# Routing and scattering each token tile inside the merge of a two-layer mixer/MoE block, and scaling gathered expert rows later in the key stage

### What is the reference?

```python
def _hier_moe(h, w_rg, b_rg, w_re, b_re, w_up, w_down):
    group_p = jax.nn.softmax((h @ w_rg + b_rg).astype(jnp.float32), axis=-1)
    g_w, g_idx = lax.top_k(group_p, 1)
    e_logits = (h @ w_re + b_re).astype(jnp.float32).reshape(*h.shape[:-1], N_GROUPS, EXPERTS_PER_GROUP)
    e_logits = jnp.take_along_axis(e_logits, g_idx[..., None], axis=-2)[..., 0, :]
    e_w, e_idx = lax.top_k(jax.nn.softmax(e_logits, axis=-1), TOP_K)
    e_w = e_w / jnp.sum(e_w, axis=-1, keepdims=True)
    expert_id = g_idx * EXPERTS_PER_GROUP + e_idx
    combine = jnp.sum(jax.nn.one_hot(expert_id, N_EXPERTS, dtype=jnp.float32) * (g_w * e_w)[..., None],
                      axis=-2).astype(h.dtype)
    gate, up = jnp.split(jnp.einsum('bld,edf->blef', h, w_up), 2, axis=-1)
    return jnp.einsum('blef,efd->bld', jax.nn.silu(gate) * up * combine[..., None], w_down)

# in each layer
    x = x + gate1 * _merge_groups((yA, yB, yC, yD), g_group_out, w_out)
    x = x + gate2 * _hier_moe(_modulate(_rms_norm(x, g_ffn_norm), shift2, scale2),
                              w_rg, b_rg, w_re, b_re, w_up, w_down)
```

### What does the change do?

- The router's choice, the ranks and the scatter of tile i-2 are made within merge turn i, each for one tile, with operations of 16 columns. A running threshold of rows for each expert carries from tile to tile: when a tile's count passes it, the expert gets the next free overflow block. The largest and second largest logits come from VectorE's `max` of eight.
- TensorE's order in a merge turn changes: the transposes of the expert input and the ranks now stand between the two halves of the output product, the logits of tile i-1 behind them. VectorE's order changes with it.
- GpSimd issues two scatters in each turn instead of all at the end. The weights of the rows and the list of overflow blocks are made after the last positions.
- In the key stage of layer 1, ScalarE scales the gathered row of tile i+2 at the end of turn i; before, it scaled that of tile i+3 right after the squares of tile i+1.

```diff
@@ -812,6 +817,13 @@
                         pool.wait_ge(m_yn, g)
                     rsqrt(mrs, mss, 4, 1.0 / GW).then_inc(m_rs, 1)
 
+                def scatter(t):
+
+                    pool.wait_ge(r_pos, fn(l, t) + 1)
+                    for a in range(2):
+                        pool.indirect_dma_start(out=hs, out_offset=bass.IndirectOffsetOnAxis(ap=posi[:, t, a:a + 1], axis=0),
+                                                in_=hTf[:, t, :], in_offset=None).then_inc(sc_done, 16)
+
                 g0 = fn(l, tl[0])
                 merge_rs(g0)
                 merge_rs(g0 + 1)
@@ -823,12 +835,10 @@
                     rsqrt(frs, fss, 1, 1.0 / D).then_inc(f_rs, 1)
                     if i + 2 < n:
                         merge_rs(g + 2)
-
-                pool.wait_ge(r_pos, l + 1)
-                for t in full(l):
-                    for a in range(2):
-                        pool.indirect_dma_start(out=hs, out_offset=bass.IndirectOffsetOnAxis(ap=posi[:, t, a:a + 1], axis=0),
-                                                in_=hTf[:, t, :], in_offset=None).then_inc(sc_done, 16)
+                    if i >= 2:
+                        scatter(tl[i - 2])
+                scatter(tl[n - 2])
+                scatter(tl[n - 1])
                 pool.wait_ge(sc_done, 16 * 2 * (lastf + 1))
@@ -956,8 +966,6 @@
                         last.then_inc(n_eva, 1)
                     if l and i + 1 < T:
                         x_squares(i + 1)
-                        if i + 3 < T:
-                            first_weights(i + 3)
                     if 0 <= i - 3 < T:
                         n = an(l, i - 3)
                         act.wait_ge(k_tp, first_of(l, i - 3))
@@ -977,6 +985,8 @@
                         act.wait_ge(k2_ps, n)
                         act.activation(kLoraT, bank(6)[:, 0:P], ACT.Copy,
                                        scale=vecT[:, l, V_KVA:V_KVA + 1]).then_inc(k_lTs, 1)
+                    if l and 2 <= i + 2 < T:
+                        first_weights(i + 2)
...
@@ -1524,22 +1534,79 @@
                     if hf:
                         last.then_inc(x1_ok, 1)
 
+                def choose_group(t):
+
+                    lg = logits[:, t, :]
+                    dve.wait_ge(lg_ok, fn(l, t) + 1)
+                    link(dve.tensor_reduce(r_max[:, t, :], lg[:, 0:NG], AX.X, ALU.max))
+                    link(dve.scalar_tensor_tensor(r_sc[t], lg[:, 0:NG], r_max[:, t, :], cst[:, K_P4:K_P4 + NG], ALU.is_ge, MUL))
+                    link(dve.tensor_reduce(r_s1[t], r_sc[t], AX.X, ALU.max))
+                    link(ts(r_neg[t], r_sc[t], r_s1[t], -BIG, ALU.is_lt, MUL))
+                    link(tt(heads(r_L[t], NG), heads(lg[:, NG:], NG), each(r_neg[t], EPG), ADD))
+                    link(dve.max(r_m8[:, t, :], r_L[t]))
+
+                def choose_experts(t):
+
+                    link(dve.scalar_tensor_tensor(r_a[t], r_L[t], r_m8[:, t, 1:2], cst[:, K_P16:K_P16 + NE], ALU.is_ge, MUL))
+                    link(dve.scalar_tensor_tensor(r_k[t], r_L[t], r_m8[:, t, 0:1], r_a[t], ALU.is_ge, ADD))
+                    link(dve.max(r_k8[t], r_k[t]))
+                    ts(r_oh1[t], r_k[t], r_k8[t][:, 0:1], None, ALU.is_equal)
+                    ts(r_oh2[t], r_k[t], r_k8[t][:, 1:2], None, ALU.is_equal)
+                    ts(r_M[:, t, :], r_k[t], r_k8[t][:, 1:2], None, ALU.is_ge).then_inc(r_m, 1)
+
+                def positions_of(t):
+
+                    f = fn(l, t)
+                    rank, count = bank(6)[:, 256:256 + NE], bank(6)[:, 256 + NE:256 + 2 * NE]
+                    thr, base = r_thr[:, t, :], r_base[:, t, :]
+                    blocks = r_end[:, t - 1, NE - 1:NE] if t > tl[0] else float(NE - 1)
+                    dve.wait_ge(r_rank, f + 1)
+                    tt(r_over[t], rank, thr, ALU.is_ge)
+                    link(tt(r_new[:, t, :], count, thr, ALU.is_gt))
+                    link(dve.tensor_tensor_scan(r_end[:, t, :], r_one, r_new[:, t, :], blocks, MUL, ADD))
+                    link(dve.scalar_tensor_tensor(r_nb[t], r_end[:, t, :], float(P), thr, MUL, SUB))
+                    link(tt(r_delta[t], r_nb[t], base, SUB))
+                    link(tt(r_over[t], r_over[t], r_delta[t], MUL))
+                    link(tt(r_over[t], r_over[t], base, ADD))
+                    link(tt(r_row[t], r_over[t], rank, ADD))
+                    dve.scalar_tensor_tensor(r_j1[t], r_row[t], 1.0, r_oh1[t], MUL, MUL, accum_out=r_pf[:, t, 0:1])
+                    link(dve.scalar_tensor_tensor(r_j2[t], r_row[t], 1.0, r_oh2[t], MUL, MUL, accum_out=r_pf[:, t, 1:2]))
+                    dve.tensor_copy(posi[:, t, :], r_pf[:, t, :]).then_inc(r_pos, 1)
+                    if t + 1 < T:
+                        tt(r_up[t], r_new[:, t, :], r_delta[t], MUL)
+                        dve.scalar_tensor_tensor(r_thr[:, t + 1, :], r_new[:, t, :], float(P), thr, MUL, ADD)
+                        link(tt(heads(r_pre[:, t + 1, :], 2), heads(r_pre[:, t, :], 2), over(r_M[:, t, :], 2), ADD))
+                        link(tt(r_base[:, t + 1, :], base, r_up[t], ADD))
+
                 for i in range(n + 2):
+                    if i >= 2:
+                        logits_out(tl[i - 2])
+                    if i >= n:
+                        choose_group(tl[i - 2])
                     if i + 1 < n:
                         for j in range(4):
                             merge_norm(tl[i + 1], j)
+                    if i == 1:
+                        dve.memset(r_one, 1.0)
+                        dve.memset(r_thr[:, tl[0], :], float(P))
+                        dve.memset(r_pre[:, tl[0], :], 0.0)
+                        link(ts(r_base[:, tl[0], :], cst[:, K_E:K_E + NE], float(P), None, MUL))
                     if 1 <= i <= n:
                         ffn_in(tl[i - 1])
+                    if 2 <= i < n:
+                        choose_group(tl[i - 2])
+                    if i >= 2:
+                        choose_experts(tl[i - 2])
                     if i < n:
                         out_add(tl[i], 0)
-                    if i >= 2:
-                        logits_out(tl[i - 2])
                     if i + 1 < n:
                         merge_evac(tl[i + 1])
+                    if 1 <= i <= n:
+                        ffn_evac(tl[i - 1])
+                    if i >= 2:
+                        positions_of(tl[i - 2])
                     if i < n:
                         out_add(tl[i], 1)
-                    if 1 <= i <= n:
-                        ffn_evac(tl[i - 1])
                     if i + 2 < n:
                         g = fn(l, tl[i + 2])
...
-                lg = logits[:, U, :]
-                dve.wait_ge(lg_ok, fn(l, T - 1) + 1)
...
+                def all_tiles(v):
+                    return v[:, 0:nt * NE].rearrange("p (t e) -> p t e", e=NE)
+
+                tt(rv(r_dif), logits[:, U, 0:NG], rv(r_max).to_broadcast([P, nt, NG]), SUB).then_inc(r_exp_in, 1)
+                tt(rv(r_e2), r_m8[:, U, 1:2], r_m8[:, U, 0:1], SUB).then_inc(r_exp_in, 1)
+
+
+                tt(all_tiles(r_en), rv(r_end), rv(r_new), MUL)
+                link(tt(all_tiles(r_ee), over(cst[:, K_E:K_E + NE], nt), rv(r_new), MUL))
+                cmp = r_cmp[:, :, 0:nt * NE]
+                link(tt(cmp, over(r_en[:, 0:nt * NE], NOV), each(cst[:, K_V:K_V + NOV], nt * NE), ALU.is_equal))
+                link(tt(cmp, cmp, over(r_ee[:, 0:nt * NE], NOV), MUL))
+                total(r_ctl[:, 0:NOV], cmp)
+                link(ts(r_ctl[:, 12:13], r_end[:, T - 1, NE - 1:NE], float(NE - 1), None, SUB))
+                dve.tensor_copy(ctl[:, 0:NOV], r_ctl[:, 0:NOV])
+                dve.tensor_copy(ctl[:, 12:13], r_ctl[:, 12:13]).then_inc(pad_ok, 1)
+
...
-
-                dve.wait_ge(r_rank, l + 1)
-                dve.tensor_copy(rv(r_rank_), bank(6)[:, 0:nt * NE].rearrange("p (t e) -> p t e", e=NE))
-                link(dve.tensor_copy(r_cnt, bank(6)[:, T * NE:T * NE + NE]))
-
-                link(ts(r_nov, r_cnt, float(P), None, ALU.is_gt))
-                link(ts(rv(r_j), rv(r_rank_), float(P), None, ALU.is_ge))
-                for m in range(2, T):
-                    link(dve.scalar_tensor_tensor(rv(r_j), rv(r_rank_), float(m * P), rv(r_j), ALU.is_ge, ADD))
-                    link(dve.scalar_tensor_tensor(r_nov, r_cnt, float(m * P), r_nov, ALU.is_gt, ADD))
-                link(dve.memset(r_one, 1.0))
-                link(dve.tensor_tensor_scan(r_end, r_one, r_nov, 0.0, MUL, ADD))
-                link(tt(r_ovb, r_end, r_nov, SUB))
-                link(tt(r_ovb, r_ovb, cst[:, K_15E:K_15E + NE], ADD))
-
-                link(tt(rv(r_t16), rv(r_j), over(r_ovb, nt), ADD))
-                link(ts(rv(r_row), rv(r_j), 0.0, None, ALU.is_gt))
-                link(tt(rv(r_t16), rv(r_t16), rv(r_row), MUL))
-                link(tt(rv(r_t16), rv(r_t16), row(K_E, NE), ADD))
-
-                link(tt(rv(r_t16), rv(r_t16), rv(r_j), SUB))
```

(85 more changed lines are left out.)

### Where does the old version spend its time?

The page is one execution under the profiler, slowest core; times in us unless marked ns, Lnnn a source line. Parts: engine busy times, 40 slices in busy tenths (PEclk is TensorE's granted clock), DMA queues, the critical chain, the costliest instruction groups (busy, mean ns, idle before and its releaser), DMA issues.

```text
span 1561.9 us, 16348 instructions
## 1 busy us (share of the span) xinstructions
PE 1320.2 (85%) x5828; PEld 731.1 (47%) x5828; DVE 484.3 (31%) x1096; ACT 376.1 (24%) x983; POOL 209.8 (13%) x391
## 2 busy tenths in 40 slices
PE   4898999999999963999977268899899946999971
PEld 1454555556665551454533134345675533454430
DVE  0341133344434450111101344123664540111104
ACT  2320122355542210111101232011564101111111
POOL 0260024400000102000000226025100010000002
PEclk9899999999999976999989679899999967999986
DMA  9997411664341127899855673000500135999674
GB/s 326 350 390 267 162 54 55 243 216 163 109 163 55 68 95 266 301 373 367 304 203 196 206 241 122 0 0 16 228 1 15 54 134 204 362 373 362 244 255 175
DMA packets 142395, 301.31 MB, mean 193 GB/s; under 512 B 10922, under 2 KB 33396, under 8 KB 142324
## 3 DMA queue, kind: packets, MB, share of 16 engines
q1 hardware_dynamic: 135216, 275.63, 49.9%
q0 software_dynamic: 5760, 20.97, 3.7%
q10 hardware_dynamic: 1348, 3.77, 0.6%
HBM read 240.06 MB, written 60.29 MB: 192 GB/s over the span
## 4 chain that ended last, share of the span: by engine, by line
PE 72%; issue 11%; DVE 5%; DMA 4%; ACT 3%; POOL 2%; POOLq 0%; ACTq 0%; DVEq 0%
PE ps L1684 63%; PE ps L1687 9%; DMA weights<-y_sorted,positions 2%; POOL h_sorted L830 1%; DVE scratch L1237 1%; DMA h_sorted<-h_transposed,positions 1%; ACT h_transposed L954 1%; POOL weights L746 1%; DVE weights L1271 0%; DVE weights L1237 0%; POOL small L723 0%; DMA keys_values<-h_sorted 0%; DMA y_sorted<-h_transposed 0%; ACT y_attention L932 0%; DVE small L1435 0%
## 5 line engine op out<-in xcount | busy, mean ns | idle before, releaser
L1684 PE MATMUL ps<-weights,keys_values 128*128 128x512 f32 x752 | 342.9, 610 | 19.8 <-DMA weights<-in_w_expert_up 9.4
L1684 PEld LDWEIGHTS ps<-weights,keys_values 128*128 128x128 f32 x752 | 145.7, 196 | 200.6 <-issue 190.8
L1684 PE MATMUL ps<-weights,h_transposed 128*128 128x512 f32 (+1 forms) x512 | 220.7, 587 | 17.0 <-ACT h_transposed L954 12.5
L1684 PEld LDWEIGHTS ps<-weights,h_transposed 128*128 128x128 f32 x512 | 100.4, 201 | 122.5 <-issue 119.3
L1684 PE MATMUL ps<-weights,scratch 128*128 128x512 f32 x296 | 133.9, 595 | 5.8 <-ACT scratch L852 5.8
L1687 PE MATMUL ps<-constants,scratch 128*128 128x128 f32 (+2 forms) x552 | 87.8, 281 | 44.2 <-ACT sgu_w_transposed L852 16.6
L1237 DVE TENSOR_TENSOR scratch<-scratch,ps 128x256 f32<-128x256 f32 (+1 forms) x43 | 19.0, 446 | 337.6 <-ACT scratch L1169 223.0
L1684 PE MATMUL ps<-h_transposed,weights 128*128 128x512 f32 (+1 forms) x288 | 109.5, 539 | 9.6 <-DVE y_conv L1237 7.9
L1687 PEld LDWEIGHTS ps<-constants,scratch 128*128 128x128 f32 (+2 forms) x552 | 63.2, 141 | 83.1 <-issue 31.6
L852 ACT ACTIVATE keys_values<-ps 128x512 f32<-128x512 f32 (+3 forms) x89 | 44.0, 494 | 189.0 <-PE ps L1687 144.5
L1684 PE MATMUL ps<-keys_values,h_transposed 96*128 96x384 f32 (+3 forms) x288 | 86.9, 502 | 1.4 <-ACT broadcast_rows L852 1.4
(11 more groups left out here) (193 smaller groups left out, 1476.4 us busy)
## 6 DMA issues: line engine op xcount, KB each, us to landing
weights<-in_w_expert_up SPq DMA_DIRECT2D x32, 2048.0 KB, 12.2
weights<-in_w_mod SPq DMA_DIRECT2D x24, 2048.0 KB, 8.4
weights<-in_w_expert_down SPq DMA_DIRECT2D x37, 1024.0 KB, 6.5
keys_values<-h_sorted SPq DMA_DIRECT2D x37, 512.0 KB, 7.3
y_sorted<-h_transposed SPq DMA_DIRECT2D x30, 512.0 KB, 6.9
h_sorted<-scratch SPq DMA_DIRECT2D x7, 2048.0 KB, 18.1
weights<-in_w_expert_up SPq DMA_DIRECT2D x10, 1024.0 KB, 5.5
weights<-in_w_out SPq DMA_DIRECT2D x4, 2048.0 KB, 7.8
```

What stands on the lines that cost most here:

```text
L1684: return pe.matmul(out, lhsT, rhs, start=start, stop=stop)
```

### How fast was the old version?

| | us |
| --- | --- |
| median of 3 runs | 1559.45 (1558.9 to 1562.72) |
| the profiled execution | 1563.71 |
| its span | 1561.9 |

### Did it help?

| | before | after |
| --- | --- | --- |
| median, us | 1559.18 | 1520.43 |
| lowest to highest | 1555.79 to 1562.72 | 1515.95 to 1525.38 |
| runs | 4 | 4 |
| span of the profiled execution | 1561.9 | 1518.4 |

What follows compares the result with a forecast made beforehand. TensorE was taken to bound the kernel, kept nearly full by the merge and the expert loop. Savings of 23 + 17 + 14 less 6 of added cost made 48 us less: 1511 us predicted, range 1498 to 1528.

Steps and rivals of the forecast that it cites:

- 40 (23 and 17): Last logits to first expert, where TensorE is starved: 23 us saved in layer 0, 17 in layer 1.
- one tile's routing: End of the merge: about 24 small VectorE operations, 0.2 us each, and the rank product, an estimated 6.5 us.
- The whole path in layer 0: Layer 0, logits to first expert: 39.8 us before, about 16.5 us after with only the last tile left.
- the 8.5 us from the last scatter's issue to TensorE: End of the merge: time from the last scatter's issue until rows reach TensorE, claimed unchanged at 8.5 us.
- the price of a merge turn: Merge turns: ranks ahead of TensorE's second output half wait for VectorE's choice, 1 us in each of six, 6 us.
- its 5.5 us: Merge turns: about 5.5 us of added VectorE work each, most fitting into 5.79 us idle before each product's eviction.
- The third term: Start of layer 1: scaling rows one tile later, after the evictions, saves 14 us; DMA keeps part of the gain.
- a turn of 12.3 us: Layer 1's key stage: ScalarE waits 9.44 us for a gather before evicting; turns should fall from 12.3 towards 9 us.

### Why was the prediction right, and where it was off?

The main cause of the 38.7 us is what was moved out of the stretch between the last router logits and the first expert, in which TensorE stands. From the last logits product to the first expert's transposes it lasted 43.4 us in layer 0 and 36.3 in layer 1, and lasts 18.7 and 19.0 after the change: 41.9 us less. The forecast was 40 (23 and 17), by a count of the small VectorE operations left for one tile and of the scatter issues. That term was near: one tile's routing was put at 6.5 us and took 6.5. The whole path in layer 0 was put at 16.5 and took 15.1, because the 8.5 us from the last scatter's issue to TensorE, taken as unchanged, fell to 6.95.

What gave these 41.9 us was separated by a run. With the routing done tile by tile but all scatters issued after the last positions, the kernel took 1547.97 us where the changed one took 1521.71 beside it, and the two stretches were 34.1 and 27.8 us. So 24.2 of the 41.9 us are scatters taken out of the stretch. The other 17.7 are what is left, and no run splits them. By the traces they are mostly the routing of the earlier tiles: from the first VectorE operation on the last logits to the first scatter behind the last positions it took 17.2 us (layer 1: 15.6) for all tiles at once, and 6.75 for one tile. In that, 1.25 us in each layer was the list of overflow blocks, which stood between the positions and the first scatter and now stands behind them.

The scatters are counted by issue first. Nearly each held GpSimd 0.95 us with 0.30 us to the next, and 16 of the 20 no longer stand behind the last positions (10 in layer 0 and 6 in layer 1, so 12.6 and 7.5 us). Most of the rest is landing: in layer 0, 5.0 us from the last issue to the read of the sorted rows when twelve were issued in a row, 3.55 when it was two; in layer 1, 4.6 to 4.8 with eight and 3.9 with two. The Trainium skill, page "DMA: Bandwidth & Descriptors", section "Anatomy of one DMA", fits a GpSimd-issued transfer by about 2.0 us plus bytes over 436e3. For 512 KB that makes an estimate of 3.2 us; the 3.55 and 3.92 us here, with another scatter issued just before, are somewhat above it.

The step that was off is the price of a merge turn. The prediction charged 1 us in each of six turns, 6 us, for ranks that stand ahead of TensorE's second output half. The merges grew by 9.9 and 6.0 us, 15.8 in all before rounding. Of the six turns, three in layer 0 and one in layer 1 grew by 2.1 to 2.2 us each, 8.7 in sum: TensorE waited 1.2 to 1.3 us for VectorE's choice, and the rank product then put its next output product off by 0.7 us. (In layer 0 these turns took 19.4 to 19.7 us instead of 17.2 to 17.4.) The other two grew by 0.4 us together. Another 6.8 us came in the second turn of each merge (3.2 and 3.6), from something the sum left out: the logits product of a tile went one turn forward, from the end of the merge, where TensorE waits for VectorE anyway (4.72 us), into the full part. In that turn TensorE also waited 1.22 us for its operand in layer 0,

```profile
488.50 1.93 PE L1703 MATMUL ps<-w_router,keys_values 128*128 128x20 f32 x16 [1.22 <-ACT keys_values L862]
```

and 1.62 us for the expert input in layer 1, whose transposes now stand between the two output halves. This part is read from the traces; no run put the logits product back.

That the wait for the choice comes from the order and not from VectorE's added work was shown by moving the choice into the 3.2 us in which VectorE waits for GpSimd ahead of the merge norm. With the same work, the turn went from 19.68 to 18.11 us and the two merges from 122.8 and 78.3 to 118.2 and 76.8. The 0.7 us above 17.44 that are left in the turn are the rank product, and the second turn stayed at 21.65 us. VectorE did have room for its 5.5 us, as the prediction held; the operations stood in the wrong place.

The third term, 14 us from the later row scaling, was near: the stretch from the first gather to layer 1's first output product went from 329.4 to 318.3 us, and with the scaling put back alone the kernel took 1532.85 us against 1521.71, 11.1 more. The mechanism was half right. The prediction had a turn of 12.3 us fall towards 9, because ScalarE would no longer wait for a gather before it evicts. ScalarE's evictions of the first four tiles lay 12.2, 12.3 and 21.6 us apart before (884.91, 897.13, 909.39 and 931.00) and lie 11.3, 14.0 and 12.6 us apart after (858.29, 869.59, 883.60 and 896.20). So the ordinary turns did not get shorter. (DMA, which the prediction called nearly full there, was busy 0.99 of 898 to 922 us in the kernel before, but only 0.64 of the 24 us ahead of the first eviction.) The gain lies in two other things: the first eviction comes 16.8 us after the first gather instead of 23.2, and the long turn fell from 21.6 us to 12.6, in which TensorE's wait for the SGU weight copy went from 14.95 us to 8.37. A run with the scaling put back and only that copy moved ahead of it had 321.5 us in the stretch against 328.0, so 6.5 of the 10 us belong to this single copy. TensorE's wait for the first eviction stayed there (8.42 us), which leaves it most of the rest. In the kernel after, the DMA queue of SyncE, VectorE and ScalarE show what held up the longest turn (timelines of the four engines, each by itself):

```profile
869.60 2.83 SPq L523 DMA_DIRECT2D weights<-in_w_in  x3
872.47 1.65 SPq L532 DMA_DIRECT2D x_tile<-x_mid  x1
881.28 1.23 DVE L1247 TENSOR_TENSOR x_tile<-x_tile,weights 128x1024 f32<-128x1024 f32 x1 [4.99 <-DMA x_tile<-x_mid]
883.09 0.28 ACT L955 ACTIVATE scratch<-ps 128x128 f32<-128x128 f32 x1 [9.92 <-DVE small L1261]
886.70 0.47 PE L1706 MATMUL ps<-constants,scratch 128*128 128x128 f32 x1 [8.37 <-ACT sgu_w_transposed L862]
```

The tile of x that the gathered rows are added to is issued behind three pieces of input weights, and VectorE can use it 8.8 us later, after a wait of 4.99. VectorE's sum for the tile before stands behind that addition, ScalarE waits 9.92 us for it, and the eviction and the SGU copy come after. With the gather's wait gone, this transfer sets this turn. In the next two turns VectorE waits only 1.8 and 1.7 us for it. All this was read from the trace; no run with another order of loads was made.

Together: -41.9 and -11.2 against the forecast -40 and -14, and +15.8 instead of +6. The forecast of 1511 us was 9 us low, mostly for the last of these, as the errors of the other two nearly cancel; 1520.43 lay in its range. Layer 0's expert stretch is also 3.0 us shorter, and TensorE waits in it 3.08 us instead of 6.22 for the weights of the first overflow block; the changed kernel's second execution has the same 249 us there. What makes these weights come sooner was not tried and stays open.

### What carries over to other kernels?

Count a stretch in which the main engine stands by what must follow its last input, and not by how busy the engines in it are: work on earlier tiles can leave it even if it gets dearer in sum (VectorE had 182 instructions more here). Where work is moved into a full stretch, its place in each engine's order is worth as much as its length: put it where the engine already waits, and ask which engine's next full piece stands behind it. And when a wait is taken away, look which transfer would have ended second: that one may set the new pace.

### What did the runs show of the hardware?

A scatter's issue on GpSimd took 0.95 us while VectorE had only small operations, and up to 2.1 us next to VectorE's 1024-wide ones (kernel after, timeline):

```profile
551.48 2.06 POOL L824 DMA_INDIRECT h_sorted<-h_transposed,positions  x1 [0.20 <-issue]
552.64 1.22 DVE L1247 TENSOR_TENSOR h_transposed<-h_transposed,keys_values 128x1024 f32<-128x1024 f32 x1
553.84 0.95 POOL L824 DMA_INDIRECT h_sorted<-h_transposed,positions  x1 [0.30 <-issue]
```

The scatters within the merge ended no wait of TensorE, so there it cost nothing. Behind the last positions it is on the path: in layer 1 the last issue took 1.55 us, beside VectorE's 704-wide operations. The Trainium skill, page "SBUF — State Buffer", section "SBUF: two separate sides", says that GpSimd and VectorE operations of some kinds, those with two SBUF inputs among them, share one port pair, which the first holds for its whole instruction. The issue above ended at 553.54, while the VectorE operation that began during it ran on to 553.86; no run here separates the port pair from other reasons.

A logits product of 16 matmuls took 1.86 us within the merge and 3.58 us after the merge's last output product, when TensorE had waited 4.72 us shortly before. The stretches 527.5 to 529.5 and 573.9 to 577.7 of the kernel after (us, busy time of PE, PEld, DVE, ACT, POOL, granted clock, DMA share, GB/s):

```profile
527.50:529.50 2.00, 2.00 (x19) 1.76 (x17) 1.38 (x2) 0.00 (x0) 0.00 (x0) 1.00 0.03 8
573.90:577.70 3.80, 3.70 (x18) 3.59 (x17) 2.28 (x17) 0.00 (x0) 0.95 (x1) 0.50 1.02 420
```

The granted clock is 1.00 in the first (2.4 GHz) and 0.50 in the second (1.2 GHz), so the product that is left at the end of this merge took 1.9 times as long.
